# Moving the first tile's gathered rows and the bias products in the tail of a mixture-of-experts trunk

**Profiler page.** One profiled execution on the slowest core, in us unless ns is written; L12 is line 12 of the kernel. 1 busy time (PEld: TensorE's weight loads), 2 busy tenths in 40 slices (PEclk: granted clock), 3 DMA queues, 4 the chain that ended last, 5 costly groups with the idle time before them and its releaser, 6 DMA issues.

```text
span 1597.9 us, 22235 instructions
## 1 busy us (share of the span) xinstructions
PE 1528.8 (96%) x8326; PEld 1163.0 (73%) x8326; DVE 1349.7 (84%) x1053; ACT 989.9 (62%) x799; POOL 187.1 (12%) x223
## 2 busy tenths in 40 slices
PE   3999989998899999999999999999999999999996
PEld 2444357847578778888888888888888888888873
DVE  5557547477879999999999999999999999999987
ACT  4022233442467777777777777777777777777772
POOL 3000112000111100000010000001100000110061
PEclk9999999998999999999999999999999999999998
DMA  9686120124679998999999999999999999999992
GB/s 374 248 342 242 53 93 29 46 80 163 232 301 379 396 385 341 386 383 391 388 380 381 397 381 398 388 385 388 381 396 390 389 395 376 389 382 386 376 375 111
DMA packets 85926, 507.14 MB, mean 317 GB/s; under 512 B 11104, under 2 KB 12432, under 8 KB 33520
## 3 DMA queue, kind: packets, MB, share of 16 engines
q1 hardware_dynamic: 71040, 454.11, 72.4%
q0 software_dynamic: 9104, 34.08, 6.0%
q10 hardware_dynamic: 5728, 18.18, 2.9%
HBM read 477.51 MB, written 28.84 MB: 317 GB/s over the span
## 4 chain that ended last, share of the span: by engine, by line
PE 89%; DVE 6%; DMA 2%; issue 1%; ACT 1%; SPq 0%; POOL 0%; DVEq 0%; POOLq 0%; ACTq 0%
PE ps L2147 65%; PE ps L1235 8%; PE ps L2163 2%; PE ps L1241 2%; PE ps L1312 2%; DMA Wt<-in_ada_w 2%; PE ps L2126 2%; PE ps L2204 1%; PE ps L2136 1%; PE ps L2058 1%; PE ps L1210 1%; DVE w_lo L1496 1%; DMA h_rows<-R 1%; PE ps L1183 0%; DVE R L936 0%
## 5 line engine op out<-in xcount | busy, mean ns | idle before, releaser
L1496 DVE TENSOR_TENSOR w_lo<-w_raw,w_hi 128x2048 fp32r<-128x2048 f32 x384 | 866.0, 2289 | 73.6 <-ACT w_hi L1490 73.0
L1490 ACT ACTIVATE w_hi<-w_raw 128x2048 fp32r<-128x2048 f32 x384 | 736.2, 1919 | 279.9 <-PE ps L2147 279.9
L2147 PE MATMUL ps<-w_hi,xTh 128*128 128x512 f32 x1024 | 407.4, 398 | 5.4 <-DVE w_lo L1496 3.5
L2147 PE MATMUL ps<-w_lo,xTh 128*128 128x512 f32 x1024 | 401.6, 392 | 0.0
L2147 PE MATMUL ps<-w_hi,xTl 128*128 128x512 f32 x1024 | 275.7, 391 | 0.0
L2147 PEld LDWEIGHTS ps<-w_hi,xTh 128*128 128x128 f32 x1024 | 193.7, 189 | 52.6 <-issue 8.1
L2147 PEld LDWEIGHTS ps<-w_hi,xTl 128*128 128x128 f32 x1024 | 193.7, 189 | 40.9
L2147 PEld LDWEIGHTS ps<-w_lo,xTh 128*128 128x128 f32 x1024 | 193.7, 189 | 38.5
L2147 PE MATMUL ps<-w_hi,aTh 128*128 128x512 f32 x512 | 202.4, 395 | 0.0
L2147 PE MATMUL ps<-w_lo,aTh 128*128 128x512 f32 x512 | 199.4, 389 | 0.0
L2147 PE MATMUL ps<-w_hi,aTl 128*128 128x512 f32 x512 | 157.6, 389 | 0.0
(11 more groups left out here) (409 smaller groups left out, 1379.9 us busy)
## 6 DMA issues: line engine op xcount, KB each, us to landing
w_raw<-in_moe_w_gu SPq DMA_DIRECT2D x256, 1024.0 KB, 6.6
w_raw<-in_moe_w_down SPq DMA_DIRECT2D x128, 1024.0 KB, 7.3
Wt<-in_ada_w SPq DMA_DIRECT2D x19, 1024.0 KB, 10.8
y_rows<-R ACTq DMA_DIRECT2D x30, 512.0 KB, 7.5
Wt<-in_w_in SPq DMA_DIRECT2D x5, 2048.0 KB, 13.7
y_rows<-Wt POOLq DMA_DIRECT2D x1, 8704.0 KB, 40.9
R<-in_ada_w SPq DMA_DIRECT2D x5, 1024.0 KB, 7.9
R<-in_x SPq DMA_DIRECT2D x2, 2048.0 KB, 10.3
```

The costliest lines, as they stand in the source:

```text
L1490: nc.scalar.activation(w_hi[:, at[-1] % HI_SLOTS, :], w_raw[:, at[-1] % RAW_SLOTS, :], ACT.Copy).then_inc(hi_rdy, 1)
L1496: nc.vector.tensor_tensor(w_lo[:, s, :], w_raw[:, s, :], w_hi[:, at[-1] % HI_SLOTS, :].bitcast(F32), ALU.subtract).then_inc(lo_rdy, 1)
L2147: ins = mm(ps[:, bank0 + c, :], x[:, k, :], w[:, 512 * (banks * i + c):512 * (banks * i + c) + 512], start=(first and i == 0 and x is xh a ...
```

**Timings so far.**

| What | us |
|---|---|
| Median of 3 runs | 1601.86 |
| Lowest and highest of them | 1599.86 and 1604.1 |
| The profiled execution | 1599.61 |
| Its span, first to last instruction | 1597.9 |
| PE busy in the span | 1528.8 |
| DVE busy | 1349.7 |
| ACT busy | 989.9 |

**Computes.**

```python
def moe_ffn(h, router_w, router_b, w_gu, b_gu, w_down, b_down):   # h: 512 tokens x 1024
    top_v, top_i = lax.top_k(_f32(xf @ router_w + router_b), TOP_K)   # 4 of 32 experts
    gates = jax.nn.softmax(top_v, axis=-1)
    ...
    def expert_block(args):                       # one block of 128 rows, all of one expert
        x_blk, e = args
        gu = x_blk @ w_gu[e] + b_gu[e]
        gate = jnp.minimum(gu[:, :D_FF], SWIGLU_LIMIT)
        up = jnp.clip(gu[:, D_FF:], -SWIGLU_LIMIT, SWIGLU_LIMIT)
        act = (up + 1.0) * (gate * jax.nn.sigmoid(SWIGLU_ALPHA * gate))
        return act @ w_down[e] + b_down[e]
    ...
    y = jnp.zeros((N, D), h.dtype).at[stok].add(yb[dest] * sg[:, None].astype(h.dtype))

    x = x + g2 * moe_ffn(...)                     # in reference()
    return rms_norm(x, norm_f)
```

**Modification.** The rows of tile 0 are scaled and added earlier. ACT's scaling (now `first_row(0)`) goes into step 31, between its splits of chunks 10 and 11. DVE's three `add_row` for tile 0 go behind its split of chunk 10, behind its split of chunk 11, and behind its split of `place(E, 0)`; the split of `place(E, 1)` moves behind `a_lo`. The first two carry the waits on `yg_in[0]` and `first_rdy`. Tile 0's gathered rows go into x ahead of the overflow branch on DVE, so `total(0)` adds only PE's part, with two instructions in the place of three. On PE the six bias products of tiles 0 to 2 go ahead of the overflow branch. To make room for the special last step, ACT's and DVE's loops end one lap earlier and steps 30 and 31 are written out.

```diff
+            def first_row(t):
+                act.wait_ge(yg_in[t], 16 * TOPK)
+                s_.activation(yg[t][0], yg[t][0], ACT.Copy, scale=gate_of[:, 0, t, 0:1]).then_inc(first_rdy, 1)
...
                 for c in range(KT, CHUNKS):
                     split_hi(act, where(c))
+                    if last and c == KT + 2:
+                        first_row(0)
...
-            with act.Fori(2, E // 2) as m:
+            with act.Fori(2, E // 2 - 1) as m:
...
+            for n in (E - 2, E - 1):
+                step(n, n % 2, at_step(n), at_step(n - 1), n - 2, E // 2 - 2, n == E - 1)
...
+            def rows_here(t):
+                dve.wait_ge(yg_in[t], 16 * TOPK)
+                dve.wait_ge(first_rdy, t + 1)
...
                 for c in range(KT, CHUNKS):
                     split_lo(dve, where(c))
+                    if last and c >= KT + 2:
+                        rows_here(0)
+                        link(add_row(0, 0, c - KT - 1))
...
             swiglu(E - 1, place(E - 1, KT - 1))
             split_lo(dve, place(E, 0))
-            split_lo(dve, place(E, 1))
+            link(add_row(0, 0, TOPK - 1))
             a_lo(E - 1)
-            split_lo(dve, place(E, 2))
-            split_lo(dve, place(E, 3))
+            for c in range(1, 4):
+                split_lo(dve, place(E, c))
+            for t in range(1, TT - 1):
+                rows_here(t)
                 for k in range(1, TOPK):
                     link(add_row(t, 0, k))
+            link(into_x(0))
             ov = overflow_count(dve)
...
-                if t < TT - 1:
+                if 0 < t < TT - 1:
...
             for c in range(4):
                 down(place(E, c), c)
+            pe.wait_ge(bdn_lo, 1)
+            for t in range(TT - 1):
+                bias_down(t, False)
             ov = overflow_count(pe)
...
-            pe.wait_ge(bdn_lo, 1)
-            for t in range(TT - 1):
-                bias_down(t, False)
             pe.wait_ge(y_last, 2)
```

More of the change, by code:

```diff
@@ L1675, in y_keep, with step @@
                 s_.activation(y_tail[i].rearrange("p (b c) -> p b c", b=2), ps[:, 6:8, :], ACT.Copy).then_inc(y_last, 1)
-            def step(n, s, where, before, yn, stored):
+            def first_row(t):
+                act.wait_ge(yg_in[t], 16 * TOPK)
+                s_.activation(yg[t][0], yg[t][0], ACT.Copy, scale=gate_of[:, 0, t, 0:1]).then_inc(first_rdy, 1)
+            def step(n, s, where, before, yn, stored, last=False):
                 sigmoid(n - 1, before(KT - 1))
@@ L1707, in _ @@
             split_hi(act, place(E, 3))
-            for t in range(TT - 1):
-                act.wait_ge(yg_in[t], 16 * TOPK)
-                s_.activation(yg[t][0], yg[t][0], ACT.Copy, scale=gate_of[:, 0, t, 0:1]).then_inc(first_rdy, 1)
+            for t in range(1, TT - 1):
+                first_row(t)
             y_keep(1, place(E, 3))
@@ L1923, in _, with add_row, into_x, step @@
             dve.wait_ge(gexp_rdy, 3)
-            def step(n, where, before, done=0):
+            def add_row(t, which, k):
+                return v.scalar_tensor_tensor(out=yg[t][0], in0=yg[t][k], scalar=gate_of[:, which, t, k:k + 1],
+                                              in1=yg[t][0], op0=ALU.mult, op1=ALU.add)
+            def into_x(t, link=link):
+                link(v.tensor_tensor(yg[t][0], yg[t][0], mod[5], ALU.mult))
+                return v.tensor_tensor(x2[:, t, :], x2[:, t, :], yg[t][0], ALU.add)
+            def rows_here(t):
+                dve.wait_ge(yg_in[t], 16 * TOPK)
+                dve.wait_ge(first_rdy, t + 1)
+            def step(n, where, before, done=0, last=False):
                 swiglu(n - 1, before(KT - 1))
@@ L1974, in _ @@
             step(TT + 1, at_step(TT + 1), at_step(TT))
-            with dve.Fori((TT + 2) // 2, E // 2) as m:
+            with dve.Fori((TT + 2) // 2, E // 2 - 1) as m:
                 for s in range(2):
                     step(2 * m + s, lambda c: lap(m, s, c), lambda c: lap(m, s, c - CHUNKS))
+            step(E - 2, at_step(E - 2), at_step(E - 3))
+            step(E - 1, at_step(E - 1), at_step(E - 2), 0, True)
             swiglu(E - 1, place(E - 1, KT - 1))
             split_lo(dve, place(E, 0))
-            split_lo(dve, place(E, 1))
+            link(add_row(0, 0, TOPK - 1))
             a_lo(E - 1)
-            split_lo(dve, place(E, 2))
-            split_lo(dve, place(E, 3))
[L1985 to L1995, removed]
+            for c in range(1, 4):
+                split_lo(dve, place(E, c))
+            for t in range(1, TT - 1):
+                rows_here(t)
                 for k in range(1, TOPK):
                     link(add_row(t, 0, k))
+            link(into_x(0))
             ov = overflow_count(dve)
             with dve.If(ov > 0):
-                for t in range(TT - 1):
+                for t in range(1, TT - 1):
                     into_x(t, link_over)
@@ L2021, in _ @@
                         link_over(add_row(t, 1, k))
+                link_over(into_x(0, link_over))
             dve.wait_ge(normf_in, 16)
```

**Estimate beforehand.** The prediction took PE to set the end, with DVE 0.29 us behind. Its terms, 5.3 - 0.3 + 0 + 0 = 5.0 us on the median 1601.86, gave 1606.9 us; range 1602.5 to 1610.

**After the run.** Run time stayed within half a per cent, up by 0.29%.

The changed kernel takes 1606.77 us (median of 9 runs, 1603.36 to 1609.43) against 1601.41 us (median of 9, 1598.9 to 1604.1) before: a ratio of 1.0029 [1.002, 1.0039], 5.4 us slower. Its profiled execution took 1603.47 us, with a span of 1601.7 us against 1597.9. That is 3.8 us more, and 1603.47 is the second lowest of the nine, so the profile shows less of the loss than the median has.

What follows compares the result with a forecast made beforehand.

Steps and rivals of the forecast that it cites:

- The wait for the gather: Tile 0's rows land at 1543.3, ACT stands some 7 us in step 31, expert 31's down products start 5.3 later.
- The split of it between two holes: PE stands 3.0 us before chunk 11 and 2.4 us before the turn of expert 31.
- the clock's rival: PE's clock halves after a hole; at the second hole it costs 1.7 us more, 1608.6; chance 0.27.
- The branch: Bias products ahead of PE's overflow branch hide 0.3 us of its 1.48 us hole; bounds nothing to all.
- the upper bound: PE's branch hole could shrink by its whole 1.48 us, as gathers loading the DMA engines are over by then.
- DVE's end: At DVE's branch and last totals, DVE adds between 0 and 0.6 us; taken as 0.
- the 0.2 of the copy: Behind expert 31's turn, `tail_add` no longer waits for ACT's copy, which gives back 0.2 us.
- The written-out loops: Steps 30 and 31 written out on ACT and DVE cost between 0 and a few tenths; taken as 0.
- the prediction's lower bound: The whole change costs at least 3.8 us, if the bias products hide all of the branch's hole.
- Rows in time: Tile 0's rows land by 1537.9, so the wait hides and nothing is lost: 1601.6 us; chance 0.14.

Runs made afterwards that it cites:

- loads held: The changed kernel with SP holding the last four weight loads until tile 0's gather has landed: 1601.49 us, ratio 0.9999 to the kernel before.
- two gathers: The changed kernel with only the first two of tile 0's four gathers issued and waited for: 1601.35 us against 1601.35 before.
- bias products put back: The changed kernel with the bias products back behind PE's overflow branch: 1607.9 us against 1601.11 before, ratio 1.0048.
- one place later: The changed kernel with tile 0's scaling and first additions behind the splits of chunk 11: 1603.29 us against 1601.11 before, ratio 1.0022.
- rows later: The changed kernel with ACT's scaling behind its split of `place(E, 1)` and DVE's additions among later down splits: 1601.67 us, ratio 1.0007 to before.
- bias only: The kernel before with only the six bias products moved ahead of PE's overflow branch: 1601.36 us against 1601.35, ratio 1.0002.
- before, POOL held: The kernel before with POOL holding tile 3's gathers until PE has used expert 31's third down chunk: 1599.23 us against 1601.36, ratio 0.9991.
- rows later, POOL held: The kernel of rows later with tile 3's gathers held on POOL as well: 1599.18 us against 1601.36 before, ratio 0.9989.

**Why the prediction came out.**

**The wait for the gather: right, in size and mechanism.** The step said 13.0 us of transfer and some 7 us of standing ACT; the rows show 13.03 and 7.34. It said that the cost is the landing time less a constant, one for one. Measured from PE's turn ahead of chunk 8, the constant was 1537.9 - 1536.64 = 1.3 us. Four kernels with the row work at that place give it, where "landed" is the start of ACT's scaling:

| kernel | landed after that turn, us | turn of expert 31 after it, us | delay against 11.81, us |
|---|---|---|---|
| loads held | 1.29 | 11.89 | 0.08 |
| two gathers | 1.96 | 12.57 | 0.76 |
| the change | 6.79 | 17.39 | 5.58 |
| bias products put back | 9.27 | 19.95 | 8.14 |

Landed less delay is 1.2, 1.2, 1.2 and 1.1 us. In the last of the four the turn waited for PE's own chunk 11 and not for DVE: from the end of a hole of 5.42 us on the granted clock stood at 0.50 for 6.83 us (1552.74 to 1559.57), and the chunk took from 1553.97 to 1559.25. The delay in the changed kernel was predicted as 5.4 and measured as 5.58.

**The split of it between two holes: the first right, the second not, and the sum unhurt.** 3.0 us were expected before chunk 11 and 2.95 measured; 2.4 before the turn, and 0.83 measured. The windows of the changed kernel around the first hole (length, busy PE, PEld, DVE, ACT, POOL; PE clock, DMA share, GB/s) show why:

```profile
1545.20:1549.64 4.44, 1.49 (x7) 1.14 (x7) 3.89 (x4) 4.44 (x5) 4.27 (x3) 1.00 0.95 377
1549.64:1553.05 3.41, 3.01 (x8) 1.80 (x6) 3.27 (x3) 1.98 (x2) 2.64 (x3) 0.50 0.59 180
1553.05:1560.00 6.95, 6.52 (x21) 3.40 (x22) 6.92 (x5) 5.95 (x5) 5.37 (x5) 1.00 0.84 282
```

After the hole the granted clock fell to 0.50 (1.2 GHz) for 3.41 us, and chunk 11's products took 1.5 us longer (4.36 us from the first start to the last end, 2.88 before). That is what filled the second hole. They had that time, since DVE's SwiGLU set the turn. This is the clock's rival in the place where the prediction said that it costs nothing. Its costly place, the sums behind the turn, ran at 1.00, so the 1.7 us of the rival didn't come. A hole of that length doesn't always bring the fall: in the kernel with the row work one place later PE stood 3.13 us just ahead of the turn, and the clock was 1.00 behind it:

```profile
1548.88:1552.00 3.12, 0.00 (x0) 0.03 (x1) 2.98 (x4) 2.66 (x2) 2.30 (x3) 1.00 1.02 393
1552.00:1558.54 6.54, 6.54 (x21) 3.39 (x22) 6.51 (x4) 5.31 (x4) 5.11 (x5) 1.00 0.89 306
```

**The branch: the step that was mis-sized.** I took 0.3 us of the hole's 1.48 as hidden; all of it went. The bounds held it, but the reason behind the value was wrong, and so was the sign to look for, a hole of "1.2 to 1.5 us" behind the bias products. The trace has a row for the branch itself on PE's sequencer, in the kernel before and in the changed one (duration in ns, start):

```profile
L2243 PEldq COMPARE_BRANCH  x1: 4771/4771/4771, 1562.7 to 1562.7; - x1
...
L2262 PEldq COMPARE_BRANCH  x1: 3351/3351/3351, 1568.9 to 1568.9; - x1
```

Over all kernels (from the load of the count on PE's sequencer to PE's next product, gather packets between, the hole, and, counted from the start of that load, when the one instruction packet was through and when the branch's row ended):

| kernel | bias products | load to next product, us | gather packets | hole, us | packet through, us | branch ends, us |
|---|---|---|---|---|---|---|
| before | behind | 5.7 | 424 | 1.48 | 4.29 | 5.64 |
| rows later | ahead | 5.9 | 359 | 1.64 | 4.34 | 5.86 |
| two gathers | ahead | 5.6 | 333 | 1.33 | 4.04 | 5.54 |
| loads held | ahead | 5.3 | 309 | 1.00 | 3.70 | 5.22 |
| bias only | ahead | 4.8 | 303 | 0.50 | 3.21 | 4.72 |
| before, POOL held | behind | 4.7 | 0 | 0.55 | 3.19 | 4.71 |
| bias products put back | behind | 4.4 | 0 | 0.18 | 2.83 | 4.34 |
| the change | ahead | 4.3 | 0 | 0 | 2.70 | 4.22 |
| one place later | ahead | 4.3 | 0 | 0 | 2.70 | 4.20 |
| rows later, POOL held | ahead | 4.2 | 19 | 0 | 2.76 | 4.20 |

In every kernel the third column less the hole is 4.2 to 4.3 us: that much of products is queued ahead of the load, whichever products they are. So moving the bias products ahead hides nothing by itself, not even the 0.3 us. What sets the hole is when the branch ends, and in all ten kernels that is 1.35 to 1.52 us after the instruction packet is through. The packet was through after 3.2 to 4.3 us among some 300 to 420 gather packets, and after 2.7 to 3.2 us with none or with 19 at the end of the stretch. The Trainium skill, Runtime: NRT & Kernel Launch (Instruction fetch mechanics), gives the mechanism: a taken branch to code that is not at hand waits for a fetch by DMA. The last two columns agree with it. That this packet is PE's own fetch is inferred from its nearly constant distance to the branch's end, and no run took the fetch away. In the quiet kernels a hole of 0.18 or 0.55 us is left with the bias products behind the branch and none with them ahead; but there the packet was through 0.1 and 0.5 us later as well, which leaves next to nothing for the move. In the prediction the empty DMA engines stood as the reason for the upper bound; that reason was the right one. The two parts of the change were tied: the stall itself pushed the branch past the gathers, and gave back 1.5 us of its own cost.

**DVE's end: inside its bounds, at the upper one.** The branch on DVE lies in 1.62 us of idle time (0.8 to 2.3 were expected). With PE's hole gone, DVE became the last, which the prediction priced at 0 to 0.6 us and took as 0. From the fixed point PE's last sum ends 3.9 us later than before (5.58 of delay less the hole's 1.48 and the 0.2 of the copy), and the last total starts 4.42 us later: 0.5 us more than PE. **The written-out loops: right.** With them and without a wait the turn stands at its 11.81 us and the time is that of before (rows later, 1.0007 [0.9997, 1.0016]), so they cost nothing that these runs can tell.

**The sum.** 5.0 us were forecast. From the fixed point the terms come to 5.58 - 0.2 - 1.48 + 0.5 = 4.4 us, which is the delay of the last total. The span shows 3.8, because the fixed point itself came 0.55 us earlier after than before (it lies between 1536.0 and 1541.2 in the ten profiles); that 3.8 is also the prediction's lower bound is chance. The median shows 5.4. So the 1606.9 us stand beside 1606.77 partly by luck: the branch gave back 1.2 us more than forecast, DVE's end took 0.5 of it again, and the median is 1 us above what the one profile shows. The landing is a term that can differ by that much. Eight of the profiles have tile 0's gathers and the weight loads as they were before (all but "two gathers" and "loads held"). In them the fourth gather took 13.0 to 16.8 us. It landed 6.7 to 8.5 us after the fixed point in the five where that point came by 1536.9, the changed kernel's among them, and 9.3 to 11.7 us after it in the three where it came at 1539.3 or later. POOL issues the gathers when a store of y is through, which took from 4.3 to 8.3 us over all profiles, and not at a point of PE's progress, as the prediction had it. That the slower of the nine executions lost more in this way is argued, not shown, since the timed runs leave no trace. Most of the spread, 1603 to 1609, needs no such cause: the kernel before spreads from 1599 to 1604 without the wait.

**The rivals.** "Rows in time" would have given no change, and so it did when the loads were held: 0.9999. Its price and its condition were right; in the changed kernel the condition wasn't met, since the 13.0 us came again. The Trainium skill, DMA: Bandwidth & Descriptors (Anatomy of one DMA), would have had this rival win, with an estimate of 3.2 us for a transfer that took 13.03; even with the four loads out of the way it took 6.3.

**What to carry to other kernels.**

A wait that is moved to an earlier place in an engine's queue costs the landing time less the time at which that place still has slack, one for one, and everything behind it in the queue pays; the transfer's own row, from issue to landing beside the traffic of that moment, tells it before the change is made. Before work of an engine that isn't last is brought forward, ask what the end gains by it: here the row work had slack where it was, and every version that didn't stall was as fast as before and no faster, until the gathers at the branch were held back. A hole at a skipped branch can be a matter of what else is in flight: look at the branch's own row and at the transfers between its first register load and the next product, and move those before you move products.

**What the runs showed of the hardware.**

- On PE the way through the skipped branch, from the load of the count to the next product, took 4.8 to 5.9 us with some 300 to 420 gather packets in flight and 4.2 to 4.7 us with none or with 19 at its end. Products queued ahead covered 4.2 to 4.3 us of it in all ten kernels. The branch's own row, 3.3 to 5.0 us long, ended 1.35 to 1.52 us after the one instruction packet of the stretch was through.
- After a PE hole of 2.95 us the granted clock stood at 0.50 for 3.41 us, in a stretch of products that had time to spare; from the end of one of 5.42 us on it stood there for 6.83 us. After a hole of 3.13 us in another kernel it stayed at 1.00.
- The same half-megabyte gather took 13.0 to 16.8 us beside the weight loads in eight profiles, and 6.3 us with the last four loads held back.
